# Embedding products of two gated layers: from full fp32 products on unsplit operands to three products of high and low parts

## Chip, cores and metric

The kernel runs on one core of a Trainium2 chip. The metric is the device time of one execution in microseconds (us); the number compared is the median of the runs.

## What is computed

Two models are run one after the other on 256 tokens of width 1024: a retention layer and a sparse attention layer, each followed by a per-layer embedding, and then a second block with a gated delta network, forgetting attention and a swiglu. The change touches the per-layer embedding only:

```python
def per_layer_embedding(h, p_i, g, w_gate, w_emb):
    gate = jax.nn.sigmoid(rmsnorm(h, g) @ w_gate)
    return h + gate * (p_i @ w_emb)
```

`h` is 256 x 1024, `p_i` 256 x 256, `w_gate` 1024 x 1024 and `w_emb` 256 x 1024. It is computed twice, once for each layer of the first model.

## The kernel before

**Weights.** All weight matrices are laid out as a list of units (`UNITS`, lines 48 to 93), each 128 x 2048 fp32 values (1 MB). SyncE streams them in this order through a ring of four buffers (`ring`). TensorE takes one unit after the other with `next_unit` (line 701).

**Products.** Nearly every product is made of three passes (`parts3`, line 691): both operands are held as a high part and a low part in the type fp32r, and TensorE computes high x high, low x high and high x low into one PSUM bank. ScalarE writes the high part of each unit into one of three buffers `high` (`split_high`, line 1495); VectorE then subtracts it from the value in the ring, in place, which leaves the low part (`split_low`, line 1901 by its helper). Both run one half unit (128 x 1024) at a time. `split_units` (line 537) puts these splits into the two engines' programs: before an engine waits for a bank that unit u fills, it splits all units up to u + 2. Where a split has to wait for a free `high` buffer, it waits for the semaphore `units_used`, which TensorE raises with the first product of each unit. All line-689 rows of the profile are products of the helper `mm`.

**The exception.** The two units named `ple_w_emb0` and `ple_w_emb1` are not split (`IS_SPLIT`, line 95). TensorE multiplies `p` and this unit as plain fp32, straight from the buffers `G1` and `ring` (line 949).

**Around the embedding.** In TensorE's program `ple` (line 929) does this, in this order: transpose the first half of `h` (eight 128 x 128 transposes, line 768); the embedding products of column half 0, into two banks; transpose the second half of `h`; the embedding products of column half 1, into two banks; then the gate projection (four units of `w_gate`, two per column half). The halves of `h` that are transposed are the sums that VectorE makes with the previous layer's output (`add_to_h`, line 1928). VectorE's program up to the first `ple` is: the four sums, then eight small operations that set up masks and zeroed buffers (lines 2037 to 2045), then `ple(0)` with the low parts of the transposed `h` (line 529). Before `ple(1)` the four sums stand directly. ScalarE's `ple` (line 1585) takes squares of `h`, makes the high parts of the transposed `h` (line 520) and copies the embedding banks to SBUF (line 1595). The engines run their programs in order, so what stands behind a waiting instruction waits with it.

Of the kernel before, what the change touches and what calls it, by code (L numbers as in the profile page):

```python
# [15 lines left out]
P = 128  # L16
D = 1024
KD = D // P
T = 256
# [18 lines left out]
RING = 4  # L38
# [52 lines left out]

UNITS = weight_units()
NU = len(UNITS)

IS_SPLIT = [not name.startswith("ple_w_emb") for name, *_ in UNITS]
SPLITS = [sum(IS_SPLIT[1:u + 1]) for u in range(NU)]

PARAM = {}
_at = 0
# [236 lines left out]
def two_models_kernel(nc, x, meta, weights, side, params, tabs, ret_tabs, p_t, gains, out):  # L336
    ctx = ExitStack()
    with ctx:
        one_pass = {}

        def sb(name, cols, parts=False):
            buf = ctx.enter_context(nc.sbuf_tensor(name, [P, cols], F32))
            if parts:

                one_pass[buf.name] = nc.alloc_sbuf_tensor_at(f"{name}_parts", [P, cols], F32R,
                                                             offset=nc.sbuf_base - 4 * cols)
            return buf

        def as_r(ap):

            return bass.AP(tensor=one_pass[ap.tensor.name], offset=ap.offset, ap=ap.ap)
# [7 lines left out]
        def sem(name):  # L359
            if name not in sems:  # L360
                sems[name] = ctx.enter_context(nc.semaphore(name))
            return sems[name]
# [10 lines left out]
        xT2 = sb("xT2", KD * TM, True)  # L373
        R = sb("R", 4 * 4096, True)
        PTb = sb("PTb", 4096, True)
        G1 = sb("G1", 2 * D)
        tmp = sb("tmp", 1024)
        nw = sb("nw", 1024)
        Pf = sb("Pf", 832)
# [86 lines left out]
        def mixed(t):  # L466

            return tuple(buf[:, 0:4 * TM].rearrange("p (k w) -> p k w", k=4)[:, :, M + t * P:M + (t + 1) * P]
                         for buf in (xT, xT2))

        class Marks:

            def __init__(self, engine, name):
# [63 lines left out]
        def split_units(engine, split, ahead):  # L537

            halves = [2]

            def up_to(u, at_most=2 * NU):
                left = at_most
                while left and halves[0] < 2 * min(u + 1, NU):
                    if IS_SPLIT[halves[0] // 2]:
                        split(halves[0] // 2, halves[0] % 2)
                        left -= 1
                    halves[0] += 1

            def wait(banks, key):
                up_to(banks.unit[key] + ahead)  # L550
                return banks.wait(engine, key)

            def after_read(banks, key):
                up_to(banks.unit[key] + ahead)
                wait_read(engine, banks, key)

            return wait, after_read, up_to
# [127 lines left out]
        def _(pe):  # L685
# [15 lines left out]
            def next_unit(k):  # L701

                u = begun[0]
                begun[0] += 1
                if u == 0:
                    pass
                elif IS_SPLIT[u]:
                    pe.wait_ge(sem("units_low"), 2 * SPLITS[u] - 1)
                else:
                    pe.wait_ge(sem(f"unit_in{u % RING}"), 16 * (u // RING + 1))  # L710
                first = [u > 0]

                def product(*args):
                    ins = mm(*args)
                    if first[0]:
                        ins.then_inc(sem("units_used"), 1)
                    first[0] = False
                    return ins

                low = ring[:, u % RING * UNIT:(u % RING + 1) * UNIT].rearrange("p (k c) -> p k c", k=k)  # L720
                hi = high[:, u % HIGH * UNIT:(u % HIGH + 1) * UNIT].rearrange("p (k c) -> p k c", k=k)
                second = [u > 0 and IS_SPLIT[u]]

                def w(i, c):
                    if second[0] and 2 * i >= k:
                        pe.wait_ge(sem("units_low"), 2 * SPLITS[u])
                        second[0] = False
                    return hi[:, i, c], low[:, i, c]

                return w, product  # L730
# [124 lines left out]
            bank = main.open(pe, ("rqk", 0))  # L855
            w, product = next_unit(KD)
            for f in range(4):
                pe.wait_ge(sem(piece_low(f)), 1)
                for half in range(2):
                    for k in (2 * f, 2 * f + 1):  # L860
                        ins = parts3(product, bank[:, half * T:(half + 1) * T], w(k, slice(half * P, (half + 1) * P)),
                                     x_src(k, M, T), half == 0 and k == 0, k == KD - 1)
# [7 lines left out]
            bank = aux.open(pe, "meta")  # L870
# [9 lines left out]
            for hd in range(RH):  # L880
                bank = aux.open(pe, ("rs", hd))
# [47 lines left out]
            def ple(n, added, ready):  # L929

                def turn_half_of(c):
                    for t in range(TT):
                        wait_read(pe, main, (added, c, t))
                    for f in (2 * c, 2 * c + 1):
                        turn(f"xT_ple{n}", f, h_tile)

                turn_half_of(0)
                pe.wait_ge(sem("pT_in"), 16)
                w, product = next_unit(2)
                for c in range(2):  # L940
                    if c:
                        turn_half_of(1)
                    for t in range(TT):
                        bank = main.open(pe, ("emb", n, c, t))
                        for k in range(2):
                            c0 = D + (n * 2 + k) * T + t * P

                            _, w_k = w(k, slice(c * 512, (c + 1) * 512))
                            ins = product(bank, G1[:, c0:c0 + P], w_k, k == 0, k == 1)
                        main.full(ins, ("emb", n, c, t))  # L950
                need("x", f"xT_ple{n}", 4)
                project_b([("pg", n, 0, t) for t in range(TT)], x_src, rows, KD)
                project_b([("pg", n, 1, t) for t in range(TT)], x_src, rows, KD, ready)
# [188 lines left out]
            bank = main.open(pe, "gates")  # L1142
# [349 lines left out]
        def _(act):  # L1492
# [90 lines left out]
            high_parts("yT1")  # L1583

            def ple(n, norm, added, at_last):
                for c in range(2):
                    for t in range(TT):
                        after_read(main, (added, c, t))
                        square(norm, c, t, h, xn)
                    high_parts(f"xT_ple{n}", slice(2 * c, 2 * c + 2))  # L1590
                    for t in range(TT):
                        key = ("emb", n, c, t)
                        bank = wait(main, key)
                        c0 = R2 + t * D + c * 512
                        main.free(act.activation(R[:, c0:c0 + 512], bank, ACT.Copy, scale=0.5), key)
                act.wait_ge(sem("half_roots"), HALVED.index(norm) + 1)
                for i in range(4):
                    if i == 2 and at_last:
                        at_last()
                    key = ("pg", n, i // 2, i % 2)  # L1600
                    bank = wait(main, key)
                    if i >= 2:
                        act.wait_ge(sem("h_ready"), 4 * n + i - 1)
                    main.free(act.activation(tmp[:, i % 2 * 512:i % 2 * 512 + 512], bank, ACT.Tanh,
                                             scale=half_root(norm, i % 2)), key)
# [290 lines left out]
        def _(dve):  # L1896
            own = Marks(dve, "dve_step")

            def low_part(hi, value):

                return dve.tensor_tensor(as_r(value), value, value_of(hi), ALU.subtract)  # L1901

            def split_low(u, n):

                dve.wait_ge(sem("units_high"), 2 * SPLITS[u] + n - 1)
                low_part(*half_of(u, n)).then_inc(sem("units_low"), 1)

            wait, after_read, split_up_to = split_units(dve, split_low, HIGH - 1)
# [105 lines left out]
            add_to_h([("ro", c, t) for c in range(2) for t in range(TT)])  # L2014

            def ple(n, at_last):
                if n == 1:
                    dve.wait_ge(sem("gain1_in"), 16)
                low_parts(f"xT_ple{n}")
                after_read(main, ("emb", n, 1, 1))  # L2020
                for i in range(4):
                    c, t = i // 2, i % 2
                    if i == 2 and at_last:
                        at_last()
                    after_read(main, ("pg", n, c, t))
                    g = tmp[:, i % 2 * 512:i % 2 * 512 + 512]
                    c0 = R2 + t * D + c * 512
                    own.then_wait(dve.scalar_tensor_tensor(g, g, 1.0, R[:, c0:c0 + 512], ALU.add, ALU.mult))
                    dve.tensor_tensor(hrow(t, c * 512, 512), hrow(t, c * 512, 512), g, ALU.add).then_inc(
                        sem("h_ready"), 1)  # L2030
                    if n == 1 and t:
                        for done in range(TT):
                            dve.wait_ge(sem("h_ready"), 4 + 2 * c + done + 1)
                            dve.tensor_tensor(xn[:, done * D + c * 512:done * D + (c + 1) * 512], hrow(done, c * 512, 512),
                                              G1[:, c * 512:(c + 1) * 512], ALU.mult).then_inc(sem("gained"), 1)
# [590 lines left out]
```

## Time and profile before

| | us |
|---|---|
| median of 3 runs (990.20 to 990.33) | 990.27 |
| the profiled execution, its own time | 988.4 |
| its span (first to last instruction) | 986.6 |
| TensorE products busy | 968.6 |
| VectorE busy | 621.9 |
| ScalarE busy | 472.1 |

The span leaves out 1.8 us around the first and the last instruction. The page's granted clock of TensorE is 0.998 of full speed over the span. An engine's busy time is the time in which it had an instruction running; products overlap at their ends, so the time from one start to the next says more of their cost than their duration.

### The profile page before, as it was taken

The page shows a single profiled execution, that of the slowest core. Times are in us where ns is not written, and L with a number is a line of the kernel's source. Part 1 is how long each engine was busy: PE and PEld are TensorE (multiplying, and loading weights), DVE is VectorE, ACT ScalarE, POOL GpSimd, SP SyncE. Part 2 cuts the span into 40 slices and gives each one's busy share as a digit, 9 for nine tenths or more (in the row PEclk, how much of TensorE's full clock was granted, in tenths as well). Part 3 has the DMA queues.
Part 4 walks back from the last instruction along what each step waited for, and adds up shares of the span by engine and source line. Part 5 has one row for each costly group of instructions (what it writes and reads, how often), then busy time and mean ns, then how long its engine had stood idle before and what let it go on. Part 6 is the DMA issues. An engine that isn't in the chain of part 4 may idle for free.

```text
span 986.6 us, 15771 instructions
## 1 busy us (share of the span) xinstructions
PE 968.6 (98%) x6364; PEld 853.3 (86%) x6364; DVE 621.9 (63%) x887; ACT 472.1 (48%) x816; POOL 116.4 (12%) x117
## 2 busy tenths in 40 slices
PE   8999999999999999999999999999999999999996
PEld 7988778778998999998778789987888899999885
DVE  4964457556884655666654477986655666766533
ACT  6234446446545543455544456664435454444432
POOL 1000022010410000101320003212320101111000
PEclk9999999999999999999999999999999999999999
DMA  8745445445556753332015454522001355555551
GB/s 310 265 155 173 164 136 174 170 168 187 186 181 213 261 209 129 126 131 87 1 38 177 170 180 151 176 93 86 8 37 44 129 192 191 194 194 191 196 188 43
DMA packets 23372, 150.55 MB, mean 153 GB/s; under 512 B 3548, under 2 KB 3832, under 8 KB 5896
## 3 DMA queue, kind: packets, MB, share of 16 engines
q1 hardware_dynamic: 22960, 149.39, 43.4%
q8 instruction: 51, 0.84, 0.3%
q10 hardware_dynamic: 344, 0.18, 0.1%
q14 instruction: 17, 0.14, 0.1%
HBM read 148.50 MB, written 1.05 MB: 152 GB/s over the span
## 4 chain that ended last, share of the span: by engine, by line
PE 95%; DVE 2%; DMA 1%; ACT 1%; issue 0%; POOL 0%; POOLq 0%; SPq 0%; DVEq 0%; ACTq 0%
PE psum L689 91%; PE psum L768 1%; PE psum L1083 1%; DMA ring<-in_weights 1%; PE psum L1390 0%; DMA h<-in_x 0%; DVE ring_parts L1901 0%; ACT R L1509 0%; PE psum L1089 0%; PE psum L1251 0%; PE psum L1212 0%; PE psum L1255 0%; DVE xT_parts L529 0%; DVE xn L2437 0%; ACT L520 0%
## 5 line engine op out<-in xcount | busy, mean ns | idle before, releaser
L1901 DVE TENSOR_TENSOR ring_parts<-ring,high_parts 128x1024 fp32r<-128x1024 f32 (+1 forms) x272 | 334.0, 1266 | 161.1 <-ACT high_parts L1502 160.2
L1502 ACT CAST high_parts<-ring 128x1024 fp32r<-128x1024 f32 x268 | 268.0, 1049 | 204.9 <-PE psum L689 164.0
L689 PE MATMUL psum<-xT_parts,high_parts 128*128 128x256 f32 (+1 forms) x960 | 216.9, 285 | 2.8 <-DVE ring_parts L1901 2.3
L689 PE MATMUL psum<-xT_parts,ring_parts 128*128 128x256 f32 (+1 forms) x672 | 192.4, 286 | 0.0
L689 PE MATMUL psum<-high_parts,R_parts 128*128 128x512 f32 (+1 forms) x592 | 177.5, 375 | 1.1 <-DVE R_parts L529 1.1
L689 PE MATMUL psum<-high_parts,xT_parts 128*128 128x512 f32 (+1 forms) x528 | 171.0, 400 | 0.0
L689 PEld LDWEIGHTS psum<-xT_parts,high_parts 128*128 128x128 f32 x960 | 162.8, 189 | 4.4 <-DVE ring_parts L1901 2.9
L689 PE MATMUL psum<-R_parts,high_parts 128*128 128x256 f32 x832 | 156.5, 277 | 0.0
L689 PEld LDWEIGHTS psum<-R_parts,high_parts 128*128 128x128 f32 x832 | 130.3, 188 | 0.0
L689 PEld LDWEIGHTS psum<-xT_parts,ring_parts 128*128 128x128 f32 x672 | 126.7, 189 | 0.1
L689 PEld LDWEIGHTS psum<-high_parts,R_parts 128*128 128x128 f32 (+1 forms) x592 | 105.0, 179 | 21.8 <-issue 1.3
L689 PEld LDWEIGHTS psum<-high_parts,xT_parts 128*128 128x128 f32 (+1 forms) x528 | 96.6, 185 | 24.5 <-issue 1.9
L689 PE MATMUL psum<-ring_parts,xT_parts 128*128 128x512 f32 (+1 forms) x280 | 110.1, 393 | 0.0
L689 PE MATMUL psum<-ring_parts,R_parts 128*128 128x512 f32 (+1 forms) x296 | 108.6, 367 | 0.0
L689 PE MATMUL psum<-R_parts,ring_parts 128*128 128x256 f32 x352 | 97.2, 276 | 0.0
L689 PE MATMUL psum<-PTb_parts,high_parts 128*128 128x256 f32 x256 | 74.5, 291 | 0.0
L689 PEld LDWEIGHTS psum<-R_parts,ring_parts 128*128 128x128 f32 x352 | 66.1, 188 | 0.0
L689 PEld LDWEIGHTS psum<-ring_parts,xT_parts 128*128 128x128 f32 (+1 forms) x280 | 51.8, 185 | 12.9
L689 PEld LDWEIGHTS psum<-ring_parts,R_parts 128*128 128x128 f32 (+1 forms) x296 | 52.0, 176 | 9.4
L689 PE MATMUL psum<-R 128*128 128x128 f32 (+4 forms) x264 | 52.7, 329 | 0.6 <-DVE R_parts L2360 0.6
L689 PEld LDWEIGHTS psum<-PTb_parts,high_parts 128*128 128x128 f32 x256 | 48.3, 189 | 0.0
L2516 POOL TENSOR_TENSOR R<-R,small 128x1024 f32<-128x1024 f32 x12 | 22.8, 1897 | 211.5 <-DVE small L2142 211.4
(306 smaller groups left out, 1085.0 us busy)
## 6 DMA issues: line engine op xcount, KB each, us to landing
ring<-in_weights SPq DMA_DIRECT2D x136, 1024.0 KB, 4.9
h<-in_x SPq DMA_DIRECT2D x4, 256.0 KB, 4.4
ring<-in_weights SPq DMA_DIRECT2D x4, 256.0 KB, 5.7
G<-in_gains SPq DMA_DIRECT2D x2, 512.0 KB, 7.3
out<-xn SPq DMA_DIRECT2D x2, 512.0 KB, 3.1
R<-in_ret_tabs SPq DMA_DIRECT2D x1, 768.0 KB, 11.4
tab<-in_tabs SPq DMA_DIRECT2D x1, 663.5 KB, 6.0
G<-in_p_t SPq DMA_DIRECT2D x1, 512.0 KB, 6.9
```

Of the source, the lines that this page charges most:

```text
L689: return pe.matmul(out, lhsT, rhs, start=first, stop=last, skip_group_check=True)
L768: ins = pe.transpose(bank[:, k * T + t * P:k * T + (t + 1) * P], src(2 * f + k, t), ident)
L1083: ins = pe.transpose(bank[:, n * P:(n + 1) * P], R[:, c0:c0 + P], ident)
L1502: act.copy(as_r(hi), value).then_inc(sem("units_high"), 1)
L1901: return dve.tensor_tensor(as_r(value), value, value_of(hi), ALU.subtract)
L2516: pool.tensor_tensor(p, p, spread(esc[:, i * 8:i * 8 + 2 * nh], 1024 // (2 * nh)), ALU.mult).then_inc(sem("nsa_p"), 1)
```

## The change

The embedding units are split like all others: the exceptions in `split_units`, in `next_unit` and in `split_low` go. The rows `p` are split too. `G1` gets an fp32r view of the same memory. At the start of its `ple`, ScalarE copies the 128 x 512 values of `p` for this layer into the first 512 columns of `PTb` as fp32r. At the start of its `ple`, VectorE subtracts them in place in `G1`. TensorE waits for that (`p_low`) where it waited for the load of `p`, and the embedding products go through `parts3`.

```diff
-IS_SPLIT = [not name.startswith("ple_w_emb") for name, *_ in UNITS]
-SPLITS = [sum(IS_SPLIT[1:u + 1]) for u in range(NU)]
...
-        G1 = sb("G1", 2 * D)
+        G1 = sb("G1", 2 * D, True)
...
+        def embedded(n):
+
+            return PTb[:, 0:2 * T], G1[:, D + n * 2 * T:D + (n + 1) * 2 * T]
...
-                    if IS_SPLIT[halves[0] // 2]:
-                        split(halves[0] // 2, halves[0] % 2)
-                        left -= 1
+                    split(halves[0] // 2, halves[0] % 2)
+                    left -= 1
...
-                if u == 0:
-                    pass
-                elif IS_SPLIT[u]:
-                    pe.wait_ge(sem("units_low"), 2 * SPLITS[u] - 1)
-                else:
-                    pe.wait_ge(sem(f"unit_in{u % RING}"), 16 * (u // RING + 1))
+                if u:
+                    pe.wait_ge(sem("units_low"), 2 * u - 1)
...
                 turn_half_of(0)
-                pe.wait_ge(sem("pT_in"), 16)
+                pe.wait_ge(sem("p_low"), n + 1)
                 w, product = next_unit(2)
...
                         for k in range(2):
-                            c0 = D + (n * 2 + k) * T + t * P
-
-                            _, w_k = w(k, slice(c * 512, (c + 1) * 512))
-                            ins = product(bank, G1[:, c0:c0 + P], w_k, k == 0, k == 1)
+                            p_k = [part[:, k * T + t * P:k * T + (t + 1) * P] for part in embedded(n)]
+                            ins = parts3(product, bank, p_k, w(k, slice(c * 512, (c + 1) * 512)), k == 0, k == 1)
                         main.full(ins, ("emb", n, c, t))
...
             def ple(n, norm, added, at_last):
+                act.wait_ge(sem("pT_in"), 16)
+                hi, value = embedded(n)
+                act.copy(as_r(hi), value).then_inc(sem("p_high"), 1)
...
             def ple(n, at_last):
+                dve.wait_ge(sem("p_high"), n + 1)
+                low_part(*embedded(n)).then_inc(sem("p_low"), 1)
                 if n == 1:
                     dve.wait_ge(sem("gain1_in"), 16)
                 low_parts(f"xT_ple{n}")
```

The order of the instructions shows where the new operations stand. On TensorE, at the first embedding, before (`tab,h` are the transposes of `h`; the names in brackets are the semaphores waited for):

```order
L768 MATMUL psum<-tab,h 128x128 [waits aux_read_by_dve,main_read_by_dve]
L768 MATMUL psum<-tab,h 128x128 x3
L768 MATMUL psum<-tab,h 128x128 [waits aux_read_by_dve]
L768 MATMUL psum<-tab,h 128x128 x3
L689 MATMUL psum<-ring,G 128x512 [waits main_read_by_dve,unit_in0,pT_in]
L689 MATMUL psum<-ring,G 128x512
L689 MATMUL psum<-ring,G 128x512 [waits main_read_by_dve]
```

and with the change:

```order
L764 MATMUL psum<-tab,h 128x128 [waits aux_read_by_dve,main_read_by_dve]
L764 MATMUL psum<-tab,h 128x128 x3
L689 MATMUL psum<-high_parts,PTb_parts 128x512 [waits main_read_by_dve,units_low,p_low]
L689 MATMUL psum<-high_parts,G_parts 128x512
L689 MATMUL psum<-ring_parts,PTb_parts 128x512
L689 MATMUL psum<-high_parts,PTb_parts 128x512 [waits units_low]
```

The order of transposes and products is kept; each plain product has become three, and the first one waits for VectorE's `p_low` and `units_low` in place of two loads.

On VectorE, from the last sums to the low parts of the transposed `h`, with the change:

```order
L1929 TENSOR_TENSOR h<-h,psum 128x512 [waits main_filled] x2
L2037 CAST ident_b<-tab 128x128 [waits tab_in]
L2038 TENSOR_TENSOR of_head<-ident_b 128x8 [waits dve_step]
L2039 TENSOR_TENSOR of_head<-of_head,ident_b 128x8 [waits dve_step]
L2040 MEMSET negc 128x136
L2041 MEMSET Pf 128x512
L2042 MEMSET nw 128x1024
L2043 MEMSET PfT 128x896
L2044 CAST causal_b<-tab 128x128 [waits dve_step]
L1898 TENSOR_TENSOR G_parts<-G,PTb_parts 128x512 [waits p_high]
L530 SCALAR_TENSOR_TENSOR xT_parts<-psum,par,xT_parts 128x256 [waits turned_high,aux_filled]
```

The row `G_parts` is the new one; all others stood there in this order before, one line number further on.

## Rows read from the trace of the kernel before

**Rows 1.** The page: busy time by engine, and the chain by line.

```profile
PE 968.6 (98%) x6364; PEld 853.3 (86%) x6364; DVE 621.9 (63%) x887; ACT 472.1 (48%) x816; POOL 116.4 (12%) x117
...
PE psum L689 91%; PE psum L768 1%; PE psum L1083 1%; DMA ring<-in_weights 1%; PE psum L1390 0%; DMA h<-in_x 0%; DVE ring_parts L1901 0%; ACT R L1509 0%; PE psum L1089 0%; PE psum L1251 0%; PE psum L1212 0%; PE psum L1255 0%; DVE xT_parts L529 0%; DVE xn L2437 0%; ACT L520 0%
```

**Rows 2.** The chain of waits, 195 to 260 us, by line.

```profile
by line: PE psum L689 94.8%; PE psum L768 5.4%
```

**Rows 3.** Timeline, products: start us, us, engine, line, op, out<-in, count.

```profile
208.08 0.39 PE L689 MATMUL psum<-ring_parts,R_parts 128*128 128x512 f32 x1
...
211.51 0.40 PE L689 MATMUL psum<-ring_parts,R_parts 128*128 128x512 f32 x1
211.75 1.04 PE L768 MATMUL psum<-tab,h 128*128 128x128 f32 x8
212.62 3.60 PE L689 MATMUL psum<-ring,G 128*128 128x512 f32 x8
216.05 1.04 PE L768 MATMUL psum<-tab,h 128*128 128x128 f32 x8
216.93 3.60 PE L689 MATMUL psum<-ring,G 128*128 128x512 f32 x8
```

**Rows 4.** Timeline, weight loads at the end of the first embedding.

```profile
219.94 0.19 PEld L689 LDWEIGHTS psum<-high_parts,xT_parts 128*128 128x128 f32 x1 [0.24 <-issue]
220.37 0.19 PEld L689 LDWEIGHTS psum<-high_parts,xT_parts 128*128 128x128 f32 x1 [0.24 <-issue]
```

**Rows 5.** Timeline, VectorE, 207 to 217 us.

```profile
207.81 2.36 DVE L1901 TENSOR_TENSOR ring_parts<-ring,high_parts 128x1024 fp32r<-128x1024 f32 x2 [8.63 <-ACT high_parts L1502]
...
211.95 0.69 DVE L1932 TENSOR_TENSOR h<-h,psum 128x512 f32<-128x512 f32 x1 [1.18 <-PE psum L689]
212.55 0.22 DVE L2038 CAST ident_b<-tab 128x128 bf16<-128x128 f32 x1
...
215.91 0.23 DVE L2045 CAST causal_b<-tab 128x128 bf16<-128x128 f32 x1
216.05 1.66 DVE L529 SCALAR_TENSOR_TENSOR xT_parts<-psum,par,xT_parts 128x256 fp32r<-128x256 f32 x4
```

**Rows 6.** Timeline, products of the second embedding.

```profile
557.60 1.04 PE L768 MATMUL psum<-tab,h 128*128 128x128 f32 x8
...
562.78 3.60 PE L689 MATMUL psum<-ring,G 128*128 128x512 f32 x8
...
566.68 0.39 PE L689 MATMUL psum<-ring_parts,xT_parts 128*128 128x512 f32 x1
```

**Rows 7.** Timeline, VectorE at the second embedding.

```profile
557.80 0.69 DVE L1932 TENSOR_TENSOR h<-h,psum 128x512 f32<-128x512 f32 x1 [1.18 <-PE psum L689]
559.22 1.66 DVE L529 SCALAR_TENSOR_TENSOR xT_parts<-psum,par,xT_parts 128x256 fp32r<-128x256 f32 x4 [0.73 <-ACT xT_parts L520]
```

**Rows 8.** Line 1901's ns min/median/max and forms; the products that its first ones release.

```profile
L1901 DVE TENSOR_TENSOR ring_parts<-ring,high_parts x272: 680/1220/3362, 9.3 to 963.8; 128x1024 fp32r<-128x1024 f32 x134, 128x512 fp32r<-128x512 f32 x2
...
10.04 0.39 PE L689 MATMUL psum<-xT_parts,high_parts 128*128 128x256 f32 x1 [0.99 <-DVE ring_parts L1901]
10.26 0.28 PE L689 MATMUL psum<-xT_parts,ring_parts 128*128 128x256 f32 x1
```

**Rows 9.** Timeline, ScalarE ahead of the first embedding.

```profile
206.73 2.00 ACT L1502 CAST high_parts<-ring 128x1024 fp32r<-128x1024 f32 x2 [8.99 <-PE psum L689]
```

**Rows 10.** Products and granted clock at start and end; windows: us, busy by engine, PEclk, DMA.

```profile
1.18 3.78 PE L689 MATMUL psum<-xn 128*128 128x256 f32 x8 [1.18 <-DVE xn L1945]
...
503.54 1.89 PE L689 MATMUL psum<-PTb,R 128*128 128x256 f32 x8
...
977.32 0.40 PE L689 MATMUL psum<-ring_parts,R_parts 128*128 128x512 f32 x1
...
981.00:982.00 1.00, 0.00 (x0) 0.00 (x0) 1.00 (x1) 1.00 (x1) 0.00 (x0) 0.97 0.00 0
982.00:983.00 1.00, 0.00 (x0) 0.00 (x0) 0.25 (x1) 0.11 (x1) 0.00 (x0) 0.50 0.00 0
```

More of the change, by code:

```diff
@@ L721, in next_unit @@
                 hi = high[:, u % HIGH * UNIT:(u % HIGH + 1) * UNIT].rearrange("p (k c) -> p k c", k=k)
-                second = [u > 0 and IS_SPLIT[u]]
+                second = [u > 0]
                 def w(i, c):
                     if second[0] and 2 * i >= k:
-                        pe.wait_ge(sem("units_low"), 2 * SPLITS[u])
+                        pe.wait_ge(sem("units_low"), 2 * u)
                         second[0] = False
@@ L1903, in split_low @@
             def split_low(u, n):
-                dve.wait_ge(sem("units_high"), 2 * SPLITS[u] + n - 1)
+                dve.wait_ge(sem("units_high"), 2 * u + n - 1)
                 low_part(*half_of(u, n)).then_inc(sem("units_low"), 1)
```

## Prediction

> **What bounds the kernel now.** I read the page first. TensorE has a product running in 98% of the span and its line 689 is 91% of the chain that ended last [rows 1]; the other engines are busy 63% and less. In the stretch around the first embedding, the chain of waits has TensorE alone [rows 2]. So a change is worth what it takes from or adds to TensorE's own row of instructions, gaps included; work on VectorE or ScalarE is free until TensorE waits for it. The timeline of the first embedding shows that row without a gap [rows 3]: transposes from 211.75 us, eight embedding records from 212.62, transposes from 216.05, eight records from 216.93. Then comes the gate projection, whose weight loads at 219.94 and 220.37 still keep the slow spacing of 0.43 us [rows 4]: from 220.37 on, the three-pass rhythm holds. I use 220.37 as the end of the embedding. What the reader should see next is VectorE beside it [rows 5]: its last sum starts at 211.95, then eight small setup operations run from 212.55 to 216.14, and only then does `ple(0)` begin, at 216.05 by the usual overlap of about 0.09. Today nobody waits for that.
>
> **Removed: the plain products.** Each embedding has 8 plain products of 128x512. The trace shows 16 records for them, since each product is issued as two. From 212.62 to 216.05 there are eight records, 0.43 us each [rows 3]; so a product costs 0.86 us and one embedding 16 x 0.43 = 6.88 us.
>
> **Added: three passes.** One embedding has 8 x 3 = 24 passes of 128x512. The nearest row is the same form in the layer before: from 208.08 to 211.51 lie five groups of three, 3.43 us, so 0.229 us a pass [rows 3]; the gate projection's groups right behind give the same within 2%. I take 0.230: 24 x 0.230 = 5.52 us. Bounds: from below the record of a plain product at half its spacing, 0.215 (two fp32r passes would fit in one 0.43), from above 0.232. TensorE's own work thus falls by 6.88 - 5.52 = 1.36 us in each embedding, 2.7 us in all.
>
> The row shows 0.86 us for a plain product and 0.69 for three passes. The Trainium skill, page "FP8 and Floating Point Precision", section "TensorE Precision Notes", says that a true fp32 product takes four passes through the array (each part with each). Counting passes, 3 for 4 would save 0.215 us a product and 3.4 us over the 16, as an estimate from that rule; the rows say 0.17 and 2.7, because a split pass brings its own weight load and is spaced at 0.229, not 0.215. The measurement decides, and the sum uses it.
>
> **Added: two units to split, and `p`.** ScalarE gets two halves of 128x1024 per embedding (2.00 us by [rows 9]) and a 128x512 copy, under 1.0 us, since half a unit takes 1.0. VectorE gets two halves (2.36 us, [rows 5]). They fall into holes: unit by unit these splits come every 5.5 us, and exactly the slot of the unsplit unit is empty today, 8.99 us idle on ScalarE before 206.73 [rows 9] and 8.63 on VectorE before 207.81 [rows 5]. The copy of `p` stands ahead of the squares of `h`, whole units earlier. I cost both at nothing. Without that cover they would cost at most the 2.36 us of VectorE, once per embedding.
>
> **Added: the wait for `p_low`, first embedding.** This is the term that decides. VectorE's subtraction of `p` stands at the start of `ple(0)`, behind the eight setup operations. It can start where the low parts of `h` start today, at 216.05 [rows 5]. It is 128x512; the shortest record of line 1901, 0.68 us, is that form [rows 8]. It ends at 216.73. TensorE starts about 0.04 us after VectorE ends (a 0.68 us split that begins at 9.3 ends near 10.0, the product starts at 10.04), and the first pass after a wait takes 0.11 us more until the next one, since its weights were not loaded ahead: 10.04 to 10.26 is 0.22, where 128x256 passes otherwise follow at 0.12 [rows 8]. Queued behind this wait on TensorE is everything, in particular the second half of the transposes. So TensorE is done with the first transposes at 211.75 + 0.87 = 212.62, stands until 216.77, and then needs 0.11 + 12 x 0.23 + 0.87 + 12 x 0.23 = 6.50 us: the end comes at 223.27 in place of 220.37, **+2.9 us**. The gap is 4.15 us. Low parts of the transposed `h` are made from 216.73 on instead of 216.05 and are finished for the first half at 218.4, well before 223.27, so no second wait follows. Unit splits that wait for `units_used` shift with TensorE.
>
> **The same wait, second embedding.** No setup stands there. The last sum starts at 557.80 [rows 7], the next operation can start 0.60 later as at 211.95 to 212.55 [rows 5], and is done at 559.08; TensorE goes on at 559.12 where its transposes end at 557.60 + 0.87 = 558.47 [rows 6]. End: 559.12 + 6.50 = 565.62. Before, it was 566.68 less two passes, 566.22 [rows 6]. **-0.6 us**. The low parts of `h` that VectorE starts at 559.22 today [rows 7] hardly move.
>
> **Sum.** +2.9 - 0.6 = +2.3 us on the profiled 988.4 us, 990.7. The runs' median is 1.9 us above the profiled time, so the forecast against it is 990.27 + 2.3 = **992.6 us**. Bounds of this mechanism: passes at 0.215 take off 48 x 0.015 = 0.7 us, no extra 0.11 takes off 0.2 more; passes at 0.232 and a subtraction of 0.75 add 0.3. So +1.4 to +2.6, with the rows that it is nearest to at the upper part.
>
> **Rival 1: the gap also costs clock.** TensorE's last product starts at 977.32 and runs 0.4 us; the granted clock is 0.97 in the stretch 981 to 982 and 0.50 from 982 on [rows 10], so it falls from 2.4 to 1.2 GHz some 4.2 us after the last product. The gap forecast for the first embedding is 4.15 us, as good as that. If the clock falls in it, the products after it run slow for a while. The price by rows: at the start of the kernel eight records of 128x256 take 3.78 us, where the same form takes 1.89 later [rows 10]; one such slow stretch loses 1.9 us. Then the change costs 2.3 + 1.9 = 4.2 us, 994.5. For it: the lengths are nearly equal. Against it: the gap is a little shorter, and other short gaps left the clock at 1.00. It decides if TensorE stands for as long as at the end of the kernel. The Trainium skill, page "TensorE: Matmul & The Clock Gate", section "Why this matters for your kernels", warns of idle gaps between bursts of products, after which the array is back at half clock. That speaks for this rival; the tail of this trace agrees with it in kind.
>
> **Rival 2: the first embedding doesn't wait (faster).** If VectorE had `p` ready before 212.62, both embeddings would give 1.36 us less the small wait: -1.36 - 0.6 = -2.0 us, 988.3. For that, the subtraction would have to be done 4.1 us earlier than its place in the order allows. Only if the setup rows do not hold up what stands behind them could it be; VectorE takes its instructions in order, so this is unlikely.
>
> **Rival 3: the delay is partly taken up later.** TensorE's row has small waits further on. If one of them hangs on a transfer or on work that does not move with TensorE, it shrinks. The waits after 220 us that I find are on VectorE or ScalarE work that itself waits for TensorE, so I see no such cover; half the delay gone would be +1.2, 991.5, not to be told from no change.
>
> **How the numbers follow.** A measurement of this kernel can tell about 0.2%, 2.0 us. Forecast 0.63, rival 1 0.20, rival 2 0.06, rival 3 0.11. Of the forecast's 0.63, 0.13 lies below +2.0 us by its bounds. Slower by over 0.2%: 0.50 + 0.20 = 0.70; within: 0.13 + 0.11 = 0.24; faster: 0.06. The range leaves out rival 2 and half of rival 3, and reaches to rival 1: 991.3 to 994.6.
>
> **What would show it.** In the profile after: TensorE idle for about 4.15 us before the first embedding product of layer 0, ended by VectorE's subtraction on line 1898; about 0.65 us at layer 1. The products follow at 0.23 us, six per bank. The VectorE rows from the identity cast to the causal cast unchanged ahead of it. The granted clock at 1.00 behind the gap, against rival 1, whose mark is passes of 0.4 us or more apart there. ScalarE's 8.99 us hole shortened by two halves. The prediction is wrong if the gap is under 3.5 us, if the clock falls, or if a second wait (for `units_low` or for the low parts of `h`) follows it.

## The result, and the profile after

| | before | changed |
|---|---|---|
| median, us (runs) | 990.02 (9) | 992.97 (9) |
| lowest to highest | 988.42 to 990.39 | 991.54 to 994.47 |
| profiled execution, own time / span | 988.4 / 986.6 | 992.19 / 990.4 |
| mean granted clock of the profiled execution | 0.998 | 0.994 |

The ratio is 1.0032, 95% interval 1.0024 to 1.0041: slower by 3.2 us (2.4 to 4.1). The forecast was 992.6 and +2.3 us. So the place and the sign were right and the size was short. In the profiled executions it was short by 1.5 us (3.8 against 2.3), about as much as one term that had been put among the rivals.

The page of the changed kernel answers to [rows 1]. TensorE is busy 1.1 us longer, although its products were forecast to need 2.7 us less: products that run at a lower clock are busy for longer. Line 689's share of the chain that ended last has gone from 91% to 88%:

```profile
PE 969.7 (98%) x6380; PEld 859.2 (87%) x6380; DVE 628.1 (63%) x893; ACT 477.3 (48%) x822; POOL 113.1 (11%) x117
...
PE psum L689 88%; DMA ring<-in_weights 1%; PE psum L764 1%; DVE ring_parts L1898 1%; DVE R L2188 1%; PE psum L1077 1%; PE psum L1384 0%; ACT high_parts L1496 0%; ACT R L1503 0%; PE psum L1083 0%; SPq L630 0%; PE psum L1245 0%; DVE h L1929 0%; DVE R L2198 0%; PE psum L1206 0%
```

TensorE's timeline at the first embedding, which answers to [rows 3] (start us, us, engine, line, op, out<-in, and in brackets the idle time before and who ended it):

```profile
211.85 1.04 PE L764 MATMUL psum<-tab,h 128*128 128x128 f32 x8
216.89 0.51 PE L689 MATMUL psum<-high_parts,PTb_parts 128*128 128x512 f32 x1 [4.00 <-DVE G_parts L1898]
217.23 0.40 PE L689 MATMUL psum<-high_parts,G_parts 128*128 128x512 f32 x1
...
219.53 0.63 PE L689 MATMUL psum<-ring_parts,PTb_parts 128*128 128x512 f32 x1
219.96 0.63 PE L689 MATMUL psum<-high_parts,PTb_parts 128*128 128x512 f32 x1
...
221.24 1.15 PE L764 MATMUL psum<-tab,h 128*128 128x128 f32 x8
...
224.97 0.62 PE L689 MATMUL psum<-high_parts,xT_parts 128*128 128x512 f32 x2
```

Two things stand here. The wait is the forecast one: 4.00 us idle, ended by the subtraction of `p`. The profile counts idle time from the end of the last transpose's record; the forecast's 4.15 us counts from where the next product would have started, 211.85 + 0.87 = 212.72, and by that measure the wait is 4.17 us. And the passes behind it begin at 0.23 us from one to the next, then lie 0.43 apart from 218.25 to 221.24, and return to 0.23 in the second half. VectorE's timeline, against [rows 5], gives the cause of the wait row by row:

```profile
212.05 0.69 DVE L1929 TENSOR_TENSOR h<-h,psum 128x512 f32<-128x512 f32 x1 [1.18 <-PE psum L689]
212.66 0.22 DVE L2037 CAST ident_b<-tab 128x128 bf16<-128x128 f32 x1
...
215.17 0.81 DVE L2043 MEMSET PfT<- 128x896 f32 x1
216.01 0.23 DVE L2044 CAST causal_b<-tab 128x128 bf16<-128x128 f32 x1
216.15 0.69 DVE L1898 TENSOR_TENSOR G_parts<-G,PTb_parts 128x512 fp32r<-128x512 f32 x1
```

The windows over the same stretch (us, busy time and instructions of PE, PEld, DVE, ACT, POOL, then the granted clock, DMA share, GB/s) give the cause of the slow passes:

```profile
216.00:217.00 1.00, 0.11 (x1) 0.11 (x2) 0.99 (x3) 0.00 (x0) 0.00 (x0) 1.00 0.00 0
217.00:218.00 1.00, 1.00 (x5) 0.81 (x6) 1.00 (x4) 0.52 (x1) 0.00 (x0) 1.00 0.00 0
218.00:219.00 1.00, 1.00 (x4) 0.81 (x3) 0.84 (x3) 1.00 (x2) 0.00 (x0) 0.52 0.60 98
219.00:220.00 1.00, 1.00 (x4) 0.71 (x4) 1.00 (x2) 0.97 (x2) 0.00 (x0) 0.50 0.66 238
...
221.00:222.00 1.00, 1.00 (x8) 0.80 (x7) 0.00 (x0) 0.52 (x2) 0.00 (x0) 0.77 0.66 279
222.00:223.00 1.00, 1.00 (x8) 0.88 (x7) 0.00 (x0) 1.00 (x4) 0.00 (x0) 1.00 0.00 0
```

The clock is at the lower level, 1.2 GHz, from about 218.0 to 221.5 us. It did not fall in the gap but 1.1 us after the products had resumed. What happened before it was the gap.

From the first transposes to the gate projection the stretch now takes 224.97 - 211.85 = 13.12 us; before it was 220.37 - 211.75 = 8.62 [rows 3, 4]. That is +4.50 us, where the forecast sum had +2.9. The rest, 1.6, is the slow stretch: seven passes at 0.43 in place of 0.23 us are 1.4 of it, the passes and transposes at its two ends the remainder.

At the second embedding (against [rows 6]) there is no slow stretch:

```profile
562.20 1.04 PE L764 MATMUL psum<-tab,h 128*128 128x128 f32 x8
563.75 0.50 PE L689 MATMUL psum<-high_parts,PTb_parts 128*128 128x512 f32 x1 [0.51 <-DVE G_parts L1898]
...
570.25 0.62 PE L689 MATMUL psum<-high_parts,xT_parts 128*128 128x512 f32 x2
```

570.25 - 562.20 = 8.05 against 8.62, -0.57 us. The splits of the embedding unit fell into the hole as expected: ScalarE has two casts at 201.35 and two at 206.84 where [rows 9] had one pair after 8.99 us idle, and no product waits for a low part of that unit.

### The profile page after: what moved, and what is told of

Read it like the earlier page. It is cut to its first block, busy times and chain, and to the rows that moved or that the text cites. A ratio compares the mean times of both kernels' runs of the same rounds, so it can differ in the third digit from the quotient of the medians.

```text
span 990.4 us, 15818 instructions
## 1 busy us (share of the span) xinstructions
PE 969.7 (98%) x6380; PEld 859.2 (87%) x6380; DVE 628.1 (63%) x893; ACT 477.3 (48%) x822; POOL 113.1 (11%) x117
## 4 chain that ended last, share of the span: by engine, by line
PE 91%; DVE 4%; DMA 1%; ACT 1%; issue 1%; SPq 1%; POOL 0%; ACTq 0%; POOLq 0%
PE psum L689 88%; DMA ring<-in_weights 1%; PE psum L764 1%; DVE ring_parts L1898 1%; DVE R L2188 1%; PE psum L1077 1%; PE psum L1384 0%; ACT high_parts L1496 0%; ACT R L1503 0%; PE psum L1083 0%; SPq L630 0%; PE psum L1245 0%; DVE h L1929 0%; DVE R L2198 0%; PE psum L1206 0%
## 5 line engine op out<-in xcount | busy, mean ns | idle before, releaser
L1898 DVE TENSOR_TENSOR ring_parts<-ring,high_parts 128x1024 fp32r<-128x1024 f32 (+1 forms) x276 | 338.5, 1265 | 153.7 <-ACT high_parts L1496 152.6
L1496 ACT CAST high_parts<-ring 128x1024 fp32r<-128x1024 f32 x272 | 271.9, 1049 | 200.6 <-PE psum L689 165.0
```

The source lines that it names most:

```text
L1496: act.copy(as_r(hi), value).then_inc(sem("units_high"), 1)
```

## The experiments

One number per kernel separates the embedding from the rest: the time from the start of the transposes at the first embedding to the start of those at the second, stage A. It holds the whole first embedding and everything up to the second. Each row is one profiled execution. The kernel before ran beside them: median 988.92 us (21 runs, 988.03 to 991.88) beside `before again`, `p` early, wait alone and setup late, and 988.73 us (15 runs, 988.43 to 990.18) beside the others. The ratios below are those of the record; they differ from the quotients of these medians by up to 0.14%, so what a change of 1 to 2 us is made of is read from the stages.

| kernel | transposes 1, us | transposes 2, us | stage A, us | against before |
|---|---|---|---|---|
| before | 211.75 | 557.60 | 345.85 | |
| changed | 211.85 | 562.20 | 350.35 | +4.50 |
| before again | 211.94 | 557.78 | 345.84 | 0.0 |
| `p` early | 212.16 | 556.65 | 344.49 | -1.36 |
| half gap | 211.72 | 558.16 | 346.44 | +0.59 |
| setup late | 212.41 | 560.38 | 347.97 | +2.12 |
| wait alone | 212.08 | 564.32 | 352.24 | +6.39 |
| long gap | 212.35 | 567.78 | 355.43 | +9.58 |
| two passes | 211.70 | 554.36 | 342.66 | -3.19 |
| changed again | 212.62 | 562.96 | 350.34 | +4.49 |

**The kernel before, again** (no edit).

> A control: the kernel before against itself. Ratio 1.000. Theory 1 (the VectorE queue holds the subtraction of p for 4.15 us, and in that gap the clock can fall for some 3.4 us): granted clock 0.998 or a little less, no clock under 1.00 between 30 and 980 us. Theory 2 (the clock falls in the middle of any run now and then, and has nothing to do with the gap): some stretch at 0.50 around 200 to 600 us here too, and mean clocks of 0.991 to 0.996 as with the change.

Measured: 990.04 us, ratio 1.0001 (0.9992 to 1.001), runs from 988.23 to 990.72. The mean clocks of the runs go from 0.992 to 0.998, so theory 2 has something in it. In the profiled execution the clock falls far from the embedding (PE's busy time alone, then the clock, DMA share, GB/s):

```profile
650.00:660.00 10.00, 10.00 (x82) 0.96 0.49 184
660.00:670.00 10.00, 10.00 (x74) 0.87 0.10 17
```

By two-us windows it is at 0.50 from about 659 to 663. In the first profiled execution of the kernel before it did not fall there. From the second transposes to the start of the last product the two executions (this one, and the first of the same kernel) take 421.28 and 419.72 us, 1.6 us apart, with the same code. The runs of this kernel do lie in two groups, 988.0 to 989.1 with mean clocks of 0.995 to 0.998, and most others 989.6 to 990.7 with mostly 0.994. So the clock does fall in executions of this kernel, but not at 212 us.

The other profiled executions show two such places, neither of them at an embedding. Wait alone, setup late and two passes also have a fall 98 to 101 us after the second transposes. Seven of the ten (changed twice, `p` early, wait alone, setup late, long gap, two passes) have one of about 3 us between 7.5 and 14 us; before, before again and half gap have none there. Wait alone has no new product and no edit that acts so early, so this early fall is not an effect of the change. Stage A holds neither place. Around the first embedding the clock falls in the four executions with a gap of 3.45 us or more (changed twice, wait alone, long gap) and in none of the six others.

**`p` early.** Both subtractions of `p` ahead of the four sums.

```diff
+            def p_low(n):
+                dve.wait_ge(sem("p_high"), n + 1)
+                low_part(*embedded(n)).then_inc(sem("p_low"), 1)
+
+            p_low(0)
             add_to_h([("ro", c, t) for c in range(2) for t in range(TT)])

             def ple(n, at_last):
-                dve.wait_ge(sem("p_high"), n + 1)
-                low_part(*embedded(n)).then_inc(sem("p_low"), 1)
...
+            p_low(1)
             add_to_h([("no", c, t) for c in range(2) for t in range(TT)])
```

> The change with both subtractions of p moved ahead of the four sums that precede each embedding on VectorE. Theory 1: no gap at 212.6, no fall of the clock there, TensorE's work falls by 1.36 us per embedding: 2.7 us under the kernel before, ratio 0.9973, about 5.7 us under the change. Theory 2: the fall stays, 1.7 us worse than that. Theory 3 (the unit splits of the embedding cost something themselves): slower than 0.9973 with a wait for units_low (line 1898, ring_parts) in front of the first embedding product.

Measured: 986.38 us, ratio 0.9964 (0.9951 to 0.9978), 2.2 to 4.8 us faster than before. TensorE's timeline at the first embedding:

```profile
212.16 1.04 PE L764 MATMUL psum<-tab,h 128*128 128x128 f32 x8
...
215.80 1.04 PE L764 MATMUL psum<-tab,h 128*128 128x128 f32 x8
...
219.44 0.62 PE L689 MATMUL psum<-high_parts,xT_parts 128*128 128x512 f32 x2
```

There is no gap and no slow stretch. The embedding takes 219.44 - 212.16 = 7.28 us in place of 8.62, so -1.34; the second gives 563.92 - 556.65 = 7.27, the same. That is the forecast's 1.36 us of products per embedding, twice, 2.7 in all. It is the whole worth of the change without its wait. The splits cost nothing here: there is no wait for a low part of the embedding unit. Theories 2 and 3 fall. This version beats both kernels.

**The wait alone.** The kernel before, with one more wait at the first embedding.

```diff
                 pe.wait_ge(sem("pT_in"), 16)
+                if n == 0:
+                    pe.wait_ge(sem("masks"), 1)
```

> The kernel before, with TensorE waiting ahead of the first embedding for the end of the setup operations (a semaphore that VectorE raises today already). No split, no p_low. The gap should run from 212.62 to about 216.2, 3.6 us. Theory 1: +3.6 us if the clock holds, up to +5.3 where it falls; the first embedding's records then lie 0.43 us or more apart. If the wait is what costs, ratio 1.0036 or more. Theory 2: +3.6 us and never a fall behind the gap. If the gap is not what costs in the change: under +2 us.

Measured: 996.07 us, ratio 1.0058 (1.0045 to 1.0072). TensorE's timeline:

```profile
212.08 1.03 PE L768 MATMUL psum<-tab,h 128*128 128x128 f32 x8
216.56 6.39 PE L689 MATMUL psum<-ring,G 128*128 128x512 f32 x8 [3.45 <-issue]
222.78 1.04 PE L768 MATMUL psum<-tab,h 128*128 128x128 f32 x8
```

and its windows (PE's busy time alone, then clock, DMA share, GB/s):

```profile
214.00:216.00 2.00, 0.00 (x0) 0.80 0.00 0
216.00:217.00 1.00, 0.44 (x1) 0.50 0.00 0
...
222.00:224.00 2.00, 2.00 (x12) 0.99 0.42 176
```

The idle time is 3.45 us, or 3.6 us by starts (216.56 - 212.95), as expected, and here the clock falls inside the gap, about 2 us after it began. The profile names no releaser ("issue"); the gap ends where VectorE's setup ends, its last cast running from 216.23 to 216.46. The clock is back at about 222.0. The plain records before that lie 0.85 us apart, and all eight take 6.22 us from 216.56 to 222.78 in place of 3.43 [rows 3]. 3.6 + 2.8 = 6.4 us, as stage A has it, more than the expectation's upper 5.3: the slow stretch was longer than assumed. So a gap of this length costs 2.8 us of slow products beside the 3.6 of waiting, without any of the new products. Theory 2 falls for this place.

**The setup behind `ple(0)`.** The change with the eight operations moved.

```diff
+            ple(0, lambda: low_parts("xT_kv", slice(0, 2)))
+
             dve.wait_ge(sem("tab_in"), 16)
             own.then_wait(dve.tensor_copy(ident_b, ident))
...
-            ple(0, lambda: low_parts("xT_kv", slice(0, 2)))
```

> The change with the eight setup operations of VectorE moved behind ple(0); the subtraction of p then stands directly behind the last sum. Theory 1: the first embedding has a gap of about 0.65 us like the second, each embedding gives -0.6 us: 1.2 us under the kernel before, ratio 0.9988, unless the setup at its new place holds up the low parts that the next stage needs (then a new wait at about 240 us, up to 3.6 us, ratio up to 1.002). Theory 2: the clock falls here as in the change.

Measured: 991.64 us, ratio 1.0023 (1.0014 to 1.0032). The gap ahead of the first embedding is down to 0.51 us, but the waits of this kernel (engine, line, what it waited for: us in total, times, longest) show one that has grown, from 1.1 us (once) in the kernel before to:

```profile
PE psum L689 <- DVE R_parts L530: 3.4, 2, 2.3
```

And VectorE's timeline shows where the setup now stands:

```profile
245.84 0.22 DVE L2039 CAST ident_b<-tab 128x128 bf16<-128x128 f32 x1
...
249.19 0.23 DVE L2046 CAST causal_b<-tab 128x128 bf16<-128x128 f32 x1
249.33 1.25 DVE L1898 TENSOR_TENSOR ring_parts<-ring,high_parts 128x1024 fp32r<-128x1024 f32 x1
```

It holds up the low parts for the next stage, and TensorE stands 2.31 us before 252.55. The expectation named that as the condition; its upper 1.002 was just passed. The clock stays at 1.00 from the first transposes of the embedding to its end, so theory 2 falls here. The setup is only moved from one wait to another; moving the one operation that is waited for was the right repair.

**Half the gap.** The first subtraction of `p` three operations earlier.

```diff
             dve.memset(Pf[:, CMP_V:CMP_V + 512], 0.0)
+            dve.wait_ge(sem("p_high"), 1)
+            low_part(*embedded(0)).then_inc(sem("p_low"), 1)
             dve.memset(nw[:, :], 0.0)
...
-                dve.wait_ge(sem("p_high"), n + 1)
-                low_part(*embedded(n)).then_inc(sem("p_low"), 1)
+                if n:
+                    dve.wait_ge(sem("p_high"), n + 1)
+                    low_part(*embedded(n)).then_inc(sem("p_low"), 1)
```

> The change with the first subtraction of p moved up by three of the eight setup operations (ahead of the 128x1024 memset). The gap should be 2.05 us in place of 4.15. If the gap is all: +0.8 us at the first embedding, -0.6 at the second, 1.0002 where the clock holds at 1.00 behind the gap. If the clock falls behind a gap of this length too: about 1.7 us more, 1.0019.

Measured: 988.24 us, ratio 0.9995 (0.9986 to 1.0004). TensorE's timeline:

```profile
211.72 1.04 PE L764 MATMUL psum<-tab,h 128*128 128x128 f32 x8
214.43 0.51 PE L689 MATMUL psum<-high_parts,PTb_parts 128*128 128x512 f32 x1 [1.67 <-DVE G_parts L1898]
217.31 1.03 PE L764 MATMUL psum<-tab,h 128*128 128x128 f32 x8
```

and of its windows the one where the changed kernel had its first slow stretch (PE alone):

```profile
218.00:219.00 1.00, 1.00 (x8) 1.00 0.98 418
```

The gap is 1.67 us in place of 4.00 (1.84 by starts, where 2.05 was expected: VectorE's subtraction began at 213.75, sooner than assumed), and the clock stays at 1.00 through and behind it. Stage A is +0.59 against +4.50: 2.3 us less gap gives 3.9 us. The difference of 1.6 is the clock. The time lies in the expectation's first case, not its second. The span's mean clock here is 0.998, the value of the first profiled execution of the kernel before.

**A long gap.** The change with the last memset made five times.

```diff
-            own.then_wait(dve.memset(PfT[:, 384:1280], 0.0))
+            for _ in range(5):
+                own.then_wait(dve.memset(PfT[:, 384:1280], 0.0))
```

> The change with the last memset made five times in place of once, which adds four times some 0.9 us to the gap: about 7.7 us. If the time follows the gap one for one and the clock's fall is priced once: 3.5 us above the change and a clock of 0.50 from inside the gap on, so up to 1.3 us more than that: ratio 1.0068 to 1.0085. If VectorE's queue is not what TensorE waits for: no change against the change, 1.003.

Measured: 997.42 us, ratio 1.0082 (1.0067 to 1.0098). TensorE's timeline:

```profile
212.35 1.03 PE L764 MATMUL psum<-tab,h 128*128 128x128 f32 x8
221.62 0.80 PE L689 MATMUL psum<-high_parts,PTb_parts 128*128 128x512 f32 x1 [8.23 <-DVE G_parts L1898]
226.90 1.07 PE L764 MATMUL psum<-tab,h 128*128 128x128 f32 x8
```

and its windows (PE alone):

```profile
216.00:217.00 1.00, 0.00 (x0) 0.86 0.00 0
217.00:218.00 1.00, 0.00 (x0) 0.50 0.00 0
...
225.00:226.00 1.00, 1.00 (x3) 0.50 1.00 426
```

The gap grew by 4.2 us to 8.23, since the repeated memsets start 1.06 us apart, not 0.9. Stage A grew from +4.50 to +9.58, by 5.1: the gap one for one, and 0.9 more since all 12 passes behind it run slow (5.28 us from 221.62 to 226.90, against 4.35 where the changed kernel's first passes were fast). So TensorE does wait for VectorE's queue, and the clock's fall adds to the gap by the work that runs slow behind it, not in proportion to its length.

**Two passes.** `p` early, without the pass that uses the low part of `p`.

```diff
-                            ins = parts3(product, bank, p_k, w(k, slice(c * 512, (c + 1) * 512)), k == 0, k == 1)
+                            w_k = w(k, slice(c * 512, (c + 1) * 512))
+                            product(bank, as_r(p_k[0]), as_r(w_k[0]), k == 0, False)
+                            ins = product(bank, as_r(p_k[0]), as_r(w_k[1]), False, k == 1)
```

> The kernel with p's subtractions moved up (0.9964 of before) with one of the three passes of each embedding product left out, the one with the low part of p. 16 passes fewer. If a pass costs TensorE 0.229 us: 3.7 us under that kernel, 0.9927. If the embedding stretch is held by something else than the passes (evictions of the four banks, the low parts of h): less, down to nothing.

Measured: 982.84 us, ratio 0.9935 (0.9919 to 0.995). Timeline:

```profile
211.70 1.03 PE L764 MATMUL psum<-tab,h 128*128 128x128 f32 x8
214.41 1.04 PE L764 MATMUL psum<-tab,h 128*128 128x128 f32 x8
217.14 0.63 PE L689 MATMUL psum<-high_parts,xT_parts 128*128 128x512 f32 x2
```

The embedding takes 217.14 - 211.70 = 5.44 us in place of 7.28: 8 passes fewer, 0.230 us each. So the stretch is held by the passes alone, at the price that the forecast took. Between the two kernels the ratio moved from 0.9964 to 0.9935, by 2.9 us; the expected 0.9927 lies inside the interval.

**The changed kernel, again** (no edit), beside the last three.

> The changed kernel again, beside the ones below. Ratio 1.003 (1.0024 to 1.0041 before). Gap of 4.0 to 4.2 us ahead of the first embedding, a stretch of granted clock 0.50 somewhere between 214 and 223 us, which costs 1 to 3 us; without such a stretch the ratio would be 1.0023.

Measured: 993.01 us, ratio 1.0038 (1.0025 to 1.0052). TensorE again stands for 4.00 us, until 217.65, and the clock falls at about 217.7, as the products resume, and is back at about 221:

```profile
217.00:218.00 1.00, 0.35 (x1) 0.86 0.00 0
218.00:219.00 1.00, 1.00 (x3) 0.50 0.00 0
...
221.00:222.00 1.00, 1.00 (x5) 0.94 0.97 410
```

None of the 14 runs of the changed kernel has a mean clock above 0.996, while the kernel with half the gap has four of eleven at 0.998. That alone does not show a fall at the embedding in each of them: none of the eleven runs of setup late is above 0.996 either, and its profile has its falls at 10 and 662 us. Only the two profiled executions show the fall behind the gap; for the other twelve it is not shown.

## Why the prediction was right, and where it was short

**Removed and added products: right.** Forecast 1.36 us per embedding; `p` early shows 1.34 and 1.35, the two-pass kernel 0.230 us a pass. Of the two counts that were weighed, the one from the rows holds: 2.7 us. The Trainium skill, page "FP8 and Floating Point Precision", section "TensorE Precision Notes", gives four passes for a true fp32 product; the estimate from that count, 3.4 us, is not what came. The prediction puts this down to the weight load that each split pass brings. Each plain record has one too (6364 of each on the page before), and no run takes a load away, so why a pass lies at 0.23 and not at half of 0.43 is open.

**Splits at no cost: right.** They stand in the holes of [rows 5, 9], and `p` early has no wait that they cause.

**The wait at the first embedding: right in place and length.** Forecast from 212.62 to 216.77, 4.15 us, with the transposes starting at 211.75; measured 4.17 and 4.16 us from start to start in the two profiled executions, 4.00 us of idle time in both. Removing it (`p` early), halving it, lengthening it, and making it without the rest of the change each moved the time as it should. **At the second embedding** -0.6 was forecast and -0.57 came.

**The clock behind the gap: the step that was mis-weighed.** Among its signs of being wrong the prediction names "if the clock falls", and it fell. The mechanism was the forecast one with rival 1 on top, so the sum was short by a term that it had at nothing. The forecast said of rival 1 that the gap was "a little shorter" than the 4.2 us after which the clock fell at the kernel's end [rows 10], and gave it 0.20. That read a single fall as a threshold. The runs show falls 1.1 us after products had resumed (changed), as they resumed (changed again), some 2 us into a gap of 3.45 us (wait alone), over 3 us into a gap of 8.23 us (long gap), and none at 1.67 us (half gap). The Trainium skill, page "TensorE: Matmul & The Clock Gate", section "Why this matters for your kernels", warns against idle gaps between bursts of products. It was the better guide here: the falls at 3.45 us and more agree with it.

With the measured 1.6 us, the sum by terms is +2.9 + 1.6 - 0.6 = +3.9 us for the profiled execution, whose time grew by 992.19 - 988.4 = 3.8. By stages that is +0.1 before the first transposes, +4.5 in stage A, and -0.8 from the second transposes on, of which the second embedding is 0.57.

The price of the rival, 1.9 us, came near the measured 1.6, and that was luck. It was taken from the first eight records of the kernel, 3.78 us in place of 1.89 [rows 10], but the profile grants the full clock there (us, busy time of PE, PEld, DVE, ACT, POOL, then the granted clock, DMA share, GB/s):

```profile
0.00:5.00 5.00, 3.78 (x8) 2.52 (x8) 0.27 (x1) 0.00 (x0) 0.35 (x7) 1.00 0.62 181
```

Whether a lower clock made these records slow is not shown. Behind a gap the loss goes by the work that runs slow: 1.6 us in the changed kernel, 2.8 us in wait alone.

**The forecast time** of 992.6 lies 0.4 us from the median of 992.97. The difference was forecast as +2.3 us; by the ratio it is +3.2 and, measured again, +3.8, so 1.4 to 1.6 times that. That the forecast time came so close is partly luck: its base, 990.27 us, was the median of three runs that all lay in the upper of the kernel's two groups, and over the later runs the kernel before reaches from 988.0 to 991.9 us. The forecast mechanism's own bounds were +1.4 to +2.6 us; the measurement is inside the stated range because that reached up to rival 1. The fall of the clock near 660 us explains the 1.6 us between the two profiled executions of the kernel before; that it makes the two groups is not shown. What sets it off was not tried; it stands in a stretch where 4x4 products are mixed with passes of 128x272, and is not part of the change.

**Rival 2** (no wait, faster) did not happen to this change, but is what `p` early does; its forecast of -2.0 us keeps the second embedding's small wait, which `p` early removes too, and the measurement is -2.2 to -4.8. **Rival 3** (part of the delay taken up later) has no support: stage A carries the delay in full.

## What to carry to other kernels

Where a change adds a wait to the engine that bounds the kernel, read what stands ahead of the awaited instruction in the other engine's queue, not only what the instruction costs: 0.69 us of subtraction behind 3.5 us of setup that nobody waited for turned a gain of 2.7 us into a loss of over 3. Then move that one instruction ahead of work that itself waits, instead of moving the setup, which may only find another wait. And price a gap of a few us on TensorE with the clock that it may cost, here 1.6 to 2.8 us on top.

## What the runs showed of the hardware

- The lower clock can begin after the gap is over: in the changed kernel the products ran for 1.1 us, mostly 0.23 us apart, before the clock went to 0.50 for about 3.5 us.
- The same 128x512 plain record took 0.43 us at 2.4 GHz and 0.85 at 1.2 GHz (from one start to the next, wait alone); a 128x512 fp32r pass 0.23 and 0.43 (changed).
- The kernel before, unchanged, has executions with and without a stretch at half clock near 660 us. They differ by about 1.6 us with identical code, which is about half of the effect measured here.
